# Two-layer decoder trunk on one core: token lists by indirect DMA, a second weight unit in halves, reordered convolution taps, norms by halves

## The chip, the cores and the metric

The kernel runs on one core of a Trainium2 chip. The metric is the device time of one execution in microseconds (us); the time before is the median of three runs. Five engines run beside each other from queues of their own: TensorE (PE, matrix products), VectorE (DVE), ScalarE (ACT), GpSimd (POOL) and SyncE (SP, which here only issues transfers). They meet at semaphores, written in the kernel by hand.

## The reference, cut to what matters

```python
for l in range(2):                                   # x: 256 tokens x 1024
    z = x @ w_in[l]                                  # 9 groups of 256 columns
    y = concat(pool(z0), short_conv(z1, z2, z3), diff_attention(z4, z5, z6), conformer_conv(z7, z8))
    x = layer_norm(ALPHA * x + y @ w_o[l])
    if l == 0: f = (silu(x @ wg) * (x @ wu)) @ wd    # dense, 2816 wide
    else:      f = top-2-of-8 routed swiglu          # 8 experts, each 3584 wide
    x = layer_norm(ALPHA * x + f)
```

The Conformer convolution has 31 taps per channel. In the routed part each token goes to its two best experts, with softmax weights over the two.

## The kernel before, in words

**Products.** Every weight matrix comes in as a sequence of *units* of 128x2048 float32 (1 MB), into seven slots `raw`. ScalarE rounds a unit to its high part (`w_hi`, L716 or L731), VectorE subtracts to get its low part (`w_lo`, L974 or L986), and TensorE makes three products per tile (`product`, L1463 to L1465: high by high, high by low, low by high). Three slots hold split units. In the routed layer units are split and used in halves, called *parts* (128x1024, six products of 512 columns each); six parts of each expert are subtracted by GpSimd (L624), the first of them part 9 of an item. TensorE waits for a part's low half, ScalarE for the part six places back to have been used, and SP for the raw slot seven units back.

**Layers.** `project` makes the nine groups of the input projection (Z0 to Z8 below; `Z_ORDER`). Between them VectorE has, in an order written by hand: the rope of the queries and keys (`rope`, at groups 3 and 4), the score maxima (`score_rows`, at 5 and 6), the mixing of the two attention maps (`mix_maps`, at 6 and 7), the subtraction of later units (`lo_of_unit`) and a number of convolution taps after each group (`Z_TAPS`: 0, 6, 8, 4, 8, 6, 2, 4, 0; the other 24 follow later). TensorE makes the second scores only once ScalarE has the exponentials of the first, and transposes the second probabilities (`transpose_probs`, L1542) once `mix_maps` is through; ScalarE then copies them (`aT_out`) and TensorE attends (`attend`, L1551).

**Norms.** `layer_norm` on VectorE works by 128-token tiles t: statistics of both 512-wide halves out of the accumulators in `bank[4]` to `bank[7]`, normalization, x ready. TensorE transposes x, ScalarE copies (`hi_of_x`), VectorE subtracts (`lo_of_x`, L1004) for four quarters, and only then the next product begins. Unused TensorE time there is filled with small products on a spare tile (`keep_busy`, L1470).

**Start.** SP issues x, the first unit in four parts, two more units, then in `load_small` the table of constants (857 KB) and nine small tables, and after them the next units.

**Routed layer.** VectorE turns the router's logits into ranks and into `slot_of[token, expert]`, the place that a token has in its expert's list. Experts are worked through as *items* (eight, and up to three more where an expert has over 128 tokens). The first item's tokens are picked by a product with a one-hot matrix; later items need a list of token numbers `tok_idx[:, item]`. It is made so: GpSimd compares a row of numbers with `slot_of` for 10 items and 2 token tiles (L645), TensorE multiplies the 20 resulting one-hot tiles with the token numbers (L1835), and VectorE turns the sums into integers (L1380):

```python
for j in range(1, MAX_ITEMS):
    for t in range(TT):
        ins = nc.gpsimd.tensor_scalar(hot_b[:, j - 1, t, :], c("iota"), slot_of[:, t, j:j + 1], None, ALU.is_equal)
ins.then_inc(hot_b_ready, 1)
```

These 20 products stand in TensorE's queue between the first item's products u0 and g1 (four parts); VectorE waits for them ahead of the item loop. GpSimd then works out, for each token, the rows of `y_store` at which the outputs of its two experts will lie (L654 to L666), and enters its own item loop: copy the item's list to `cur_idx`, gather the rows of x (`xg`, L629), then its six subtractions. The gathered rows are needed towards the end of the item. `y_rows` are gathered in the last item.

Of the kernel before, what the change touches and what calls it, by code (L numbers as in the profile page):

```python
# [7 lines left out]
F32 = mybir.dt.float32  # L8
F32R = mybir.dt.float32r
BF16 = mybir.dt.bfloat16  # L10
# [220 lines left out]
def hybrid_trunk(nc, consts, x, positions, w_in, w_o, pool_w, pool_scale, sconv_w, diff_lambda, diff_subln_g,  # L231
                 conf_dw, conf_ln_g, conf_ln_b, ln1_g, ln1_b, ln2_g, ln2_b, ffn_wg, ffn_wu, ffn_wd,
                 router_w, moe_wg, moe_wu, moe_wd, out):
    with ExitStack() as ctx:
# [44 lines left out]
        row_idx = sb("row_idx", [P, TT, 2], I32)  # L279
        row_gate = sb("row_gate", [P, TT, 2])  # L280
# [71 lines left out]
        tokens_b = work[:, 6216:6217].bitcast(BF16)  # L352
        xg = w(6224, 1024)
        y_rows = w(7248, 4096).rearrange("p (t j n) -> p t j n", t=TT, j=2)
        hot_b = work[:, 7248:7248 + 10 * TT * 64].bitcast(BF16).rearrange("p (i t s) -> p i t s", i=10, t=TT)
# [8 lines left out]
        x_rows = nc.dram_tensor("x_rows", (SEQ + MAX_ITEMS, D), F32).ap()  # L364
        y_store = nc.dram_tensor("y_store", (MAX_ITEMS + 1, P, D), F32).ap()
# [3 lines left out]
        first_hi, first_lo = sem("first_hi"), sem("first_lo")  # L369
        w_hi_ready, w_lo_ready, w_used = sem("w_hi_ready"), sem("w_lo_ready"), sem("w_used")  # L370
# [21 lines left out]
        h_hi_ready, h_lo_ready, ffn_psum = sem("h_hi_ready"), sem("h_lo_ready"), sem("ffn_psum")  # L392
        x32_ready, x32_last, logits_psum, logits_off, logits_exp = sem("x32_ready"), sem("x32_last"), sem("logits_psum"), sem("logits_off"), sem("logits_exp")
# [7 lines left out]
        hot_b_ready, idx_psum, idx_ready, idx_set = sem("hot_b_ready"), sem("idx_psum"), sem("idx_ready"), sem("idx_set")  # L401
# [94 lines left out]
        def _(sp):  # L496
            def load_small():

                first = CONST_AT["first"][1]
                sp.dma_start(cst[:, first:], consts[:, first:]).then_inc(consts_loaded, 16)  # L500
                sp.dma_start(rows[R_DW:R_DW + 62], conf_dw.rearrange("l j (h c) -> (j h) l c", h=2)).then_inc(rows_loaded, 16)
                sp.dma_start(rows[R_SW:R_SW + 6], sconv_w.rearrange("l j (h c) -> (j h) l c", h=2)).then_inc(rows_loaded, 16)
                for r, m in ((R_PS, pool_scale), (R_LG, conf_ln_g), (R_LB, conf_ln_b)):
                    sp.dma_start(rows[r:r + 2], m.rearrange("l (h c) -> h l c", h=2)).then_inc(rows_loaded, 16)
                for b in range(2):
                    sp.dma_start(rows[R_SG:R_SG + 1, :, 64 * b:64 * b + 64], diff_subln_g.rearrange("(a l) n -> a l n", a=1)).then_inc(rows_loaded, 16)
# [1396 lines left out]
```

## Time and profile before

| | |
|---|---|
| median of 3 runs | 1402.28 us (1401.6 to 1402.3) |
| profiled execution | 1401.31 us, of which 1399.5 us are the span from the first to the last instruction |
| TensorE clock, mean granted | 0.993 of full speed |
| TensorE, VectorE, ScalarE, GpSimd busy | 98%, 83%, 68%, 14% of the span |
| HBM traffic | 311 GB/s over the span |

Stretches of the span: to 118 us the first layer's mixers, to 307 us the dense layer, to 418 us the second layer's mixers, to 431 us routing, from there the items of about 118 us each. Times in the profile are us from the span's start. A row of instructions gives start, duration, engine, line, operation, output and inputs, and in brackets how long the engine was idle before and who released it. "Landing" is the end of a transfer, counted from its issue.

### The profile page before, as it was taken

To read this page: it belongs to the slowest core of one execution; us is meant where nothing else is said; L and a number is where in the kernel's file an instruction comes from. 1 tells how busy PE (TensorE), PEld (TensorE's weight loads), DVE (VectorE), ACT (ScalarE), POOL (GpSimd) and SP (SyncE) were. 2 spreads that over 40 slices of the span, in tenths; PEclk is the share of its full clock that TensorE was granted. 3 is DMA by queue.
4 is the path that set the end of the run, shared out by engine and by line. 5 is a ranking of instruction groups with operands and counts; after the bars stand their busy time and mean duration, and the time that the engine had idled before them with its cause. 6 is when DMAs were issued, how large, how long until landed. Compare 5 with 4: busy or idle time off the path is not lost.

```text
span 1399.5 us, 20517 instructions
## 1 busy us (share of the span) xinstructions
PE 1364.8 (98%) x7138; PEld 1145.3 (82%) x7138; DVE 1158.1 (83%) x1162; ACT 944.8 (68%) x972; POOL 195.4 (14%) x137
## 2 busy tenths in 40 slices
PE   8999999999998999999999999999999999999996
PEld 7867999989856788888888888888888888888884
DVE  6976444467968799899998989998999988999997
ACT  5433333343526688887888888788888888888883
POOL 1000000000016512013012112201211120120100
PEclk9999999999999999999999999999999999999999
DMA  9806655556248899999999999999999999999991
GB/s 307 306 30 214 207 181 181 182 160 201 91 151 344 287 388 384 386 383 371 395 372 373 390 369 393 369 400 380 374 388 370 378 391 374 390 364 385 381 403 62
DMA packets 154139, 435.76 MB, mean 311 GB/s; under 512 B 8268, under 2 KB 49888, under 8 KB 154091
## 3 DMA queue, kind: packets, MB, share of 16 engines
q1 hardware_dynamic: 149914, 421.62, 81.6%
q0 software_dynamic: 2736, 9.09, 1.7%
q10 hardware_dynamic: 1440, 4.40, 1.0%
q8 instruction: 31, 0.51, 0.2%
q14 instruction: 18, 0.14, 0.0%
HBM read 426.65 MB, written 8.43 MB: 311 GB/s over the span
## 4 chain that ended last, share of the span: by engine, by line
PE 88%; DVE 5%; POOL 2%; SPq 1%; issue 1%; DMA 1%; ACT 1%; DVEq 0%
PE pair L1463 27%; PE pair L1465 27%; PE pair L1464 27%; PE pair L1613 2%; POOL work L645 2%; PE pair L1797 2%; DMA raw<-in_w_in_dram 1%; DVE w_lo L986 1%; PE pair L1562 1%; DVE work L1049 1%; DVE w_lo L974 0%; SPq L522 0%; PE pair L1845 0%; DVE xs L1025 0%; DVE stats L1019 0%
## 5 line engine op out<-in xcount | busy, mean ns | idle before, releaser
L986 DVE TENSOR_TENSOR w_lo<-raw,w_hi 128x1024 fp32r<-128x1024 f32 x630 | 785.0, 1287 | 46.6 <-ACT w_hi L731 22.2
L731 ACT ACTIVATE w_hi<-raw 128x1024 fp32r<-128x1024 f32 x672 | 708.9, 1061 | 168.1 <-PE pair L1465 164.4
L1463 PE MATMUL pair<-w_hi,a_hi 128*128 128x512 f32 (+1 forms) x944 | 368.2, 390 | 0.1
L1465 PE MATMUL pair<-w_hi,a_lo 128*128 128x512 f32 (+1 forms) x944 | 364.9, 387 | 0.0
L1464 PE MATMUL pair<-w_lo,a_hi 128*128 128x512 f32 (+1 forms) x944 | 364.6, 386 | 0.0
L624 POOL TENSOR_TENSOR w_lo<-raw,w_hi 128x1024 fp32r<-128x1024 f32 x42 | 119.9, 2856 | 645.2 <-ACT w_hi L731 645.2
L1463 PE MATMUL pair<-w_hi,h_hi 128*128 128x512 f32 x536 | 209.4, 391 | 0.3 <-DVE h_lo L1373 0.3
L1464 PE MATMUL pair<-w_lo,h_hi 128*128 128x512 f32 x536 | 208.7, 389 | 0.0
L1465 PE MATMUL pair<-w_hi,h_lo 128*128 128x512 f32 x536 | 208.6, 389 | 0.0
L1465 PEld LDWEIGHTS pair<-w_hi,a_lo 128*128 128x128 f32 x944 | 177.8, 188 | 36.1
L1463 PEld LDWEIGHTS pair<-w_hi,a_hi 128*128 128x128 f32 x944 | 177.8, 188 | 35.0 <-issue 0.5
L1464 PEld LDWEIGHTS pair<-w_lo,a_hi 128*128 128x128 f32 x944 | 177.9, 188 | 34.6
L974 DVE TENSOR_TENSOR w_lo<-raw,w_hi 128x2048 fp32r<-128x2048 f32 x52 | 118.9, 2289 | 84.9 <-ACT w_hi L716 84.8
L1463 PE MATMUL pair<-a_hi,w_hi 128*128 128x256 f32 x608 | 174.5, 287 | 3.6 <-DVE a_lo L1004 2.3
L1464 PE MATMUL pair<-a_lo,w_hi 128*128 128x256 f32 x608 | 172.0, 283 | 0.0
L1465 PE MATMUL pair<-a_hi,w_lo 128*128 128x256 f32 x608 | 172.0, 283 | 0.0
L716 ACT ACTIVATE w_hi<-raw 128x2048 fp32r<-128x2048 f32 x52 | 99.4, 1911 | 72.5 <-PE pair L1465 63.1
L1463 PEld LDWEIGHTS pair<-a_hi,w_hi 128*128 128x128 f32 x608 | 116.6, 192 | 7.4 <-DVE a_lo L1004 3.8
L1463 PEld LDWEIGHTS pair<-w_hi,h_hi 128*128 128x128 f32 x536 | 100.7, 188 | 21.0 <-issue 0.7
L1465 PEld LDWEIGHTS pair<-w_hi,h_lo 128*128 128x128 f32 x536 | 100.6, 188 | 21.0
L1464 PEld LDWEIGHTS pair<-a_lo,w_hi 128*128 128x128 f32 x608 | 116.6, 192 | 1.3 <-issue 1.0
L1464 PEld LDWEIGHTS pair<-w_lo,h_hi 128*128 128x128 f32 x536 | 100.7, 188 | 20.3
(222 smaller groups left out, 887.7 us busy)
## 6 DMA issues: line engine op xcount, KB each, us to landing
raw<-in_moe_wg_dram SPq DMA_DIRECT2D x112, 1024.0 KB, 7.5
raw<-in_moe_wu_dram SPq DMA_DIRECT2D x112, 1024.0 KB, 7.2
raw<-in_moe_wd_dram SPq DMA_DIRECT2D x112, 1024.0 KB, 7.5
raw<-in_w_in_dram SPq DMA_DIRECT2D x17, 1024.0 KB, 5.5
raw<-in_ffn_wg_dram SPq DMA_DIRECT2D x11, 1024.0 KB, 5.4
raw<-in_ffn_wu_dram SPq DMA_DIRECT2D x11, 1024.0 KB, 5.4
raw<-in_ffn_wd_dram SPq DMA_DIRECT2D x11, 1024.0 KB, 5.2
raw<-in_w_o_dram SPq DMA_DIRECT2D x8, 1024.0 KB, 8.7
```

The lines of the kernel that those rows point to most:

```text
L624: nc.gpsimd.tensor_tensor(w_lo[:, slot, half], raw[:, n % RAW_SLOTS, half], w_hi[:, slot, half].bitcast(F32), ALU.subtract).then_inc(w_lo_ ...
L645: ins = nc.gpsimd.tensor_scalar(hot_b[:, j - 1, t, :], c("iota"), slot_of[:, t, j:j + 1], None, ALU.is_equal)
L716: nc.scalar.activation(w_hi[:, split_slot(n), :], raw[:, n % RAW_SLOTS, :], ACT.Copy).then_inc(w_hi_ready, 1)
L731: nc.scalar.activation(w_hi[:, split_slot(n), half], raw[:, n % RAW_SLOTS, half], ACT.Copy).then_inc(w_hi_ready, 1)
L974: nc.vector.tensor_tensor(w_lo[:, s, :], raw[:, n % RAW_SLOTS, :], w_hi[:, s, :].bitcast(F32), ALU.subtract).then_inc(w_lo_ready, 1)
L986: nc.vector.tensor_tensor(w_lo[:, slot, half], raw[:, n % RAW_SLOTS, half], w_hi[:, slot, half].bitcast(F32), ALU.subtract).then_inc(w_lo_ ...
L1049: ins = nc.vector.scalar_tensor_tensor(conf_acc[:, h, :], window, tap, conf_acc[:, h, :], ALU.mult, ALU.add)
L1463: nc.tensor.matmul(target, s_hi, m_hi, start=first, stop=False)
L1464: nc.tensor.matmul(target, s_hi, m_lo, start=False, stop=False)
L1465: return nc.tensor.matmul(target, s_lo, m_hi, start=False, stop=last)
L1613: last = nc.tensor.matmul(bank[4 + 2 * t + h][:], y32[:, 2 * pair + k, t * P:(t + 1) * P], rows_[:, k, 512 * h:512 * h + 512], start=False ...
L1797: last_ = nc.tensor.transpose(t_pair[:, f * P:(f + 1) * P], m_h[:, f * P:(f + 1) * P], ident)
```

## The change

1. **Token lists.** The comparisons, the 20 products and the conversion go. A table `tok_table` in HBM is filled with a neutral number at the start. GpSimd's row computation (L654 to L666) runs directly after routing, without three of its steps; VectorE turns it into row numbers `slot_row` ahead of the item loop; GpSimd scatters the token numbers (4 bytes each) into `tok_table` with four indirect DMAs, waits for all, and then fetches each item's list from the table with a DMA in place of the copy. The clipping of unused rows moves to VectorE, in the last item.
2. **Start.** The second unit is split in halves on ScalarE and VectorE, with TensorE waiting for each. The small tables are issued by GpSimd after the first part of the first unit has landed, the constants by SP ahead of the sixth unit. Two conversions of constants move from group 0 to group 3 on VectorE.
3. **Taps.** In the first layer `Z_TAPS` becomes 0, 6, 8, 4, 0, 14, 2, 4, 0: eight taps move from before the first score maxima to after them.
4. **Norms and first products.** The last accumulation of tile 1 is ordered so that its left half ends first, and its statistics wait for that half alone. The quarters are subtracted in the order 0, 2, 1, 3, and TensorE begins the next product with the first ones it needs.

```diff
@@ SP @@
-                if n == SPLIT_SLOTS:
-                    load_small()
+                if n == 2 * SPLIT_SLOTS - 1:
+                    sp.dma_start(cst[:, first:], consts[:, first:]).then_inc(consts_loaded, 16)
@@ GpSimd, start @@
+            step(nc.gpsimd.memset(tok_idx[:], SEQ))
             step(nc.gpsimd.memset(pool_mat[:], 0.0))
+            pool.wait_ge(first_unit[0], 16)
+            pool.dma_start(rows[R_DW:R_DW + 62], ...)
...
+            pool.dma_start(router_raw[:], router_w[0].rearrange("(k p) e -> p k e", p=P)).then_inc(router_loaded, 16)
             pool.wait_ge(z_ready, 1)
...
+            pool.dma_start(tok_table.rearrange("(p i) a -> p (i a)", p=P), tok_idx[:]).then_inc(table_filled, 16)
@@ GpSimd, experts @@
                 pool.wait_ge(routed, 1)
-                step(nc.gpsimd.tensor_copy(tokens_b, c("tokens")))
-                for j in range(1, MAX_ITEMS):
-                    for t in range(TT):
-                        ins = nc.gpsimd.tensor_scalar(hot_b[:, j - 1, t, :], c("iota"), slot_of[:, t, j:j + 1], None, ALU.is_equal)
-                ins.then_inc(hot_b_ready, 1)
...
-                pool.wait_ge(idx_ready, 1)
+                pool.wait_ge(table_filled, 16)
+                pool.wait_ge(tokens_ready, 1)
+                pool.wait_ge(picks_ready, 2)
+                for t in range(TT):
+                    for j in range(2):
+                        nc.gpsimd.indirect_dma_start(tok_table[:, :], bass.IndirectOffsetOnAxis(ap=slot_row[:, t, j:j + 1], axis=0),
+                                                     tok_int[:, t:t + 1], None,
+                                                     bounds_check=(MAX_ITEMS + 1) * P - 1).then_inc(table_written, 16)
+                pool.wait_ge(table_written, 16 * 2 * TT)
                 pool.wait_ge(x_stored, X_STORES)
                 last = pool.value_load(item_int[0:1, 13:14], min_val=NE - 1, max_val=MAX_ITEMS - 1)
                 with pool.Fori(0, last) as item:
                     pool.wait_ge(item_psum, item + 1)
-                    nc.gpsimd.tensor_copy(cur_idx[:], tok_idx[:, bass.ds(item, 1)]).then_inc(idx_set, 1)
-                    pool.wait_ge(idx_set, item + 1)
+                    list_ = pool.snap(item)
+                    pool.dma_start(cur_idx[:], tok_table[2 * P:, :].rearrange("(i p) a -> i p a", p=P)[bass.ds(list_, 1)].rearrange("i p a -> p (i a)")).then_inc(idx_loaded, 16)
+                    pool.wait_ge(idx_loaded, item * 16 + 16)
                     gather_rows(cur_idx[:, 0:1], x_rows[:, :], xg, item + SEQ, xg_loaded)
@@ VectorE @@
-            Z_TAPS = (0, 6, 8, 4, 8, 6, 2, 4, 0)
+            Z_TAPS = ((0, 6, 8, 4, 0, 14, 2, 4, 0), (0, 6, 8, 4, 8, 6, 2, 4, 0))
...
+                    for p, (ready, done) in enumerate(((second_hi, second_lo), (w_hi_ready, w_lo_ready))):
+                        part = slice(UNIT // 2 * p, UNIT // 2 * (p + 1))
+                        dve.wait_ge(ready, p + 1)
+                        nc.vector.tensor_tensor(w_lo[:, 1, part], raw[:, 1, part], w_hi[:, 1, part].bitcast(F32), ALU.subtract).then_inc(done, 1)
...
-                    lo_of_x(2)
+                    lo_of_x(2, (0, 2, 1, 3))
...
+                    if l == 0 and i == 3:
+                        dve.wait_ge(consts_loaded, 16)
+                        nc.vector.tensor_copy(ident_b[:], ident)
+                        nc.vector.tensor_copy(causal_b[:], c("causal")).then_inc(tables_ready, 1)
...
+                    elif h == 0:
+                        dve.wait_ge(left_psum, 2)
...
+            nc.vector.tensor_scalar(tok_int, c("tokens"), float(SEQ), None, ALU.add).then_inc(tokens_ready, 1)
...
-            dve.wait_ge(idx_psum, 1)
-            nc.vector.tensor_scalar(tok_idx[:, 0:MAX_ITEMS - 1], t_pair[:, 1:MAX_ITEMS], float(SEQ), None, ALU.add).then_inc(idx_ready, 1)
+            dve.wait_ge(picks_ready, 1)
+            nc.vector.tensor_reduce(row_gate[:], row_gates, AX_X, ALU.add)
+            step(nc.vector.tensor_reduce(row_f, row_pick, AX_X, ALU.add))
+            nc.vector.tensor_copy(slot_row[:], row_f).then_inc(picks_ready, 1)
@@ TensorE @@
+                        if i == 0 and h == 0 and k == 0:
+                            pe.wait_ge(xt_lo, 4 * (2 * l) + (3, 2)[l])
+                        if i == 0 and h == 0 and k == KT // 2:
+                            pe.wait_ge(xt_lo, 4 * (2 * l + 1))
...
-            pe.wait_ge(hot_b_ready, 1)
-            for j in range(1, MAX_ITEMS):
-                for t in range(TT):
-                    ins_ = nc.tensor.matmul(t_pair[:, j:j + 1], hot_b[:, j - 1, t, :], tokens_b[:, t:t + 1], start=(t == 0), stop=(t == TT - 1))
-            ins_.then_inc(idx_psum, 1)
             pe.wait_ge(mg_act, 1)
             gate_up(LEAD, "g", 1, MOE_UNIT, 0, 0)
-            pe.wait_ge(idx_ready, 1)
```

## Rows read from the trace of the kernel before

**Rows 1.** The page's first part: busy us of each engine, share, count.
```profile
PE 1364.8 (98%) x7138; PEld 1145.3 (82%) x7138; DVE 1158.1 (83%) x1162; ACT 944.8 (68%) x972; POOL 195.4 (14%) x137
```
**Rows 2.** Waits on TensorE: who for whom, us in total, times, longest.
```profile
PE pair L1835 <- POOL work L645: 8.4, 1, 8.4
PE pair L1528 <- ACT work L769: 2.7, 1, 2.7
...
PE pair L1463 <- DVE w_lo L974: 1.2, 1, 1.2
```
**Rows 3.** The chain that ended last, around 450 us: start, us, what.
```profile
432.24 24.95 POOL work L645 x20
457.23 0.69 PE pair L1835 x20
...
461.94 0.23 PE pair L1464
...
470.56 0.88 PE pair L1797 x8
```
**Rows 4.** Windows: busy us of PE, PEld, DVE, ACT, POOL, clock, DMA share, GB/s.
```profile
58.50:61.50 3.00, 2.53 (x12) 1.10 (x16) 2.93 (x10) 2.61 (x4) 0.00 (x0) 0.50 0.76 221
...
451.00:451.50 0.50, 0.00 (x0) 0.00 (x0) 0.00 (x0) 0.00 (x0) 0.50 (x2) 0.52 1.03 410
...
461.00:461.50 0.50, 0.50 (x3) 0.43 (x2) 0.46 (x1) 0.50 (x1) 0.50 (x1) 0.74 0.00 0
```
**Rows 5.** GpSimd's timeline from 457 us on.
```profile
457.26 0.24 POOL L654 TENSOR_SCALAR work<-work 128x8 f32<-128x8 f32 x1
...
464.94 1.28 POOL L666 TENSOR_TENSOR work<-work,gate_of 128x32 f32<-128x32 f32 x1
...
467.27 1.27 POOL L629 DMA_INDIRECT work<-x_rows,cur_idx  x1 [0.92 <-POOL cur_idx L673]
472.75 2.41 POOL L624 TENSOR_TENSOR w_lo<-raw,w_hi 128x1024 fp32r<-128x1024 f32 x1 [4.21 <-ACT w_hi L731]
483.51 3.49 POOL L624 TENSOR_TENSOR w_lo<-raw,w_hi 128x1024 fp32r<-128x1024 f32 x1 [8.35 <-ACT w_hi L731]
```
**Rows 6.** VectorE's timeline from 449 us on.
```profile
449.69 1.20 DVE L1367 TENSOR_TENSOR work<-work,pair 128x1024 f32<-128x1024 f32 x1
...
459.07 2.38 DVE L986 TENSOR_TENSOR w_lo<-raw,w_hi 128x1024 fp32r<-128x1024 f32 x2 [0.94 <-issue]
```
**Rows 7.** Transfers: issues with KB each and median us to landing.
```profile
pool_mat<-in_pool_w_dram POOLq DMA_DIRECT2D x8, 16.0 KB, 5.7
...
router_raw<-in_router_w_dram SPq DMA_DIRECT2D x1, 32.0 KB, 4.1
```
**Rows 8.** All indirect gathers (L629), and the last four on GpSimd's timeline.
```profile
DMA to landing us min/median/max: 6.9/8.9/12.3
...
1320.65 1.50 POOL L629 DMA_INDIRECT work<-y_store,row_idx  x1 [67.92 <-DMA y_store<-work]
...
1325.12 1.05 POOL L629 DMA_INDIRECT work<-y_store,row_idx  x1 [0.30 <-issue]
```
**Rows 9.** Timelines of VectorE and TensorE in the first layer.
```profile
28.39 0.28 DVE L1193 CAST causal_b<-cst 128x256 bf16<-128x256 f32 x1
...
35.87 2.29 DVE L974 TENSOR_TENSOR w_lo<-raw,w_hi 128x2048 fp32r<-128x2048 f32 x1 [1.07 <-ACT w_hi L716]
...
71.20 1.67 DVE L1122 SCALAR_TENSOR_TENSOR work<-work,row_inv 128x256 f32<-128x256 f32 x4
...
76.77 2.00 PE L1551 MATMUL pair<-work 128*128 128x64 f32 x16 [0.37 <-ACT work L777]
```
**Rows 10.** Timelines of VectorE and TensorE at the norm after the dense layer.
```profile
307.35 1.29 DVE L1019 BATCH_NORM_STATS2 stats<-pair 128x6 f32<-128x512 f32 x2 [0.94 <-PE pair L1465]
...
311.70 2.48 DVE L1004 TENSOR_TENSOR a_lo<-pair,a_hi 128x512 fp32r<-128x512 f32 x4
...
314.23 0.39 PE L1463 MATMUL pair<-a_hi,w_hi 128*128 128x256 f32 x1 [0.86 <-DVE a_lo L1004]
```

More of the change, by code:

```diff
@@ L496, in _ @@
         def _(sp):
[L497 to L506, printed above, removed]
-                sp.dma_start(a_mix[:, 0:DEPTH * 128], diff_lambda.rearrange("l a n -> (l a n)").partition_broadcast(P)).then_inc(lam_loaded, 16)
-                sp.dma_start(router_raw[:], router_w[0].rearrange("(k p) e -> p k e", p=P)).then_inc(router_loaded, 16)
+            first = CONST_AT["first"][1]
             for t in range(TT):
@@ L792, in _ @@
                         hi_of_first(p)
-                    units[0] = 1
-                    hi_of_unit(2)
+                    act.wait_ge(raw_loaded[1], 16)
+                    for p, done in enumerate((second_hi, w_hi_ready)):
+                        part = slice(UNIT // 2 * p, UNIT // 2 * (p + 1))
+                        nc.scalar.activation(w_hi[:, 1, part], raw[:, 1, part], ACT.Copy).then_inc(done, 1)
+                    units[0] = 2
+                    hi_of_unit(1)
                 else:
@@ L1497, in project @@
                     m_hi, m_lo = split_pair(0, KT)
+                elif l == 0 and i == 1:
+                    units[0] = 2
+                    m_hi, m_lo = split_pair(1, KT)
                 else:
@@ L1567, in down_tile @@
                 tokens = slice(t * P, (t + 1) * P)
-                for k in range(2):
-                    for h in range(2):
-                        half = slice(512 * h, 512 * h + 512)
+                for h in range(2):
+                    half = slice(512 * h, 512 * h + 512)
+                    for k in range(2):
                         last = product(bank[4 + 2 * t + h][:], (hi[:, k0 + k, tokens], lo[:, k0 + k, tokens]),
                                        (m_hi[:, k, half], m_lo[:, k, half]), first and k == 0, final and k == 1)
+                    if final and t == 1 and h == 0:
+                        last.then_inc(left_psum, 1)
                 return last
@@ L1610, in mix_plain @@
                 rows_ = tiles(raw[:, u % RAW_SLOTS, :], 2)
[L1611 to L1612 removed]
+                for h in range(2):
+                    for k in range(2):
                         last = nc.tensor.matmul(bank[4 + 2 * t + h][:], y32[:, 2 * pair + k, t * P:(t + 1) * P],
                                                 rows_[:, k, 512 * h:512 * h + 512], start=False, stop=(n == NWO - 1 and k == 1))
+                    if t == 1 and n == NWO - 1 and h == 0:
+                        last.then_inc(left_psum, 1)
                 if t == 1:
```

60 lines of the change are left out of this document (33 added, 27 removed).

## The prediction

> **What bounds the kernel.** First the page's busy shares: TensorE is busy for 1364.8 of 1399.5 us [rows 1], so a change pays only where it shortens one of TensorE's waits, or a stretch at a lower clock. I therefore went to the waits on TensorE next. One stands out: 8.4 us for GpSimd's comparisons; the next are 2.7 us for the exponentials of the first layer and 1.2 us for the second unit's low half [rows 2]. The chain of waits shows the first in place: 20 comparisons take GpSimd from 432.2 to 457.2 us, TensorE having stopped 8.4 us before that end, at 448.8; then come the 20 small products, 0.7 us [rows 3]. The windows add what the waits hide: the granted clock falls to 0.5 (1.2 of 2.4 GHz) 2.2 us after TensorE has stopped, and is back only at about 461.2, so that 3.3 us of real work after the small products ran at half speed and cost 1.65 us more. After the 2.7 us wait it was low from 58.5 to 61.5 too [rows 4].
>
> **Part 1, what the lists give back.** 8.4 + 0.7 + 1.65 = 10.8 us. The transposition that stood at 470.56 [rows 3] would come at 459.8.
>
> **Part 1, what they cost.** GpSimd's row computation takes 9.0 us from L654 to L666 [rows 5], with three steps more than it will have. Begun at 431 instead of 457 it ends by 440, beside the first item's products: nothing. VectorE reads it after its product at 449.69, which ends at 450.9 [rows 6]. Three operations on at most 32 columns are new there; the smallest row near is 0.24 us for 8 columns on GpSimd [rows 5], so 0.6 us: `slot_row` at 451.5. Then, as before, 0.94 us of issue [rows 6] and the first subtraction of the items (half of 2.38 us), ready at 453.6. TensorE has four parts from 448.8 on, each six products of 0.23 us [rows 3], so 1.37 us: it wants that part at 454.3. VectorE is just in time.
>
> GpSimd is not. What is queued on it behind the scatters is the list's fetch, the gather and then its first subtraction, part 9. The four indirect DMAs begin at 451.5; the four gathers at the end start 1.5 us apart [rows 8], which puts the last at 456.0. A small transfer's landing is the disputed price. The scatter of 128 words to HBM is nowhere in this trace. Nearest are 16 KB pieces issued by GpSimd under a full load of weights, 5.7 us, with 4.1 us for 32 KB from SP below [rows 7] and the gathers of 512 KB above, 6.9 to 12.3 us with a median of 8.9 [rows 8]. I take 5.7 for scatter and fetch alike, since bytes matter little in both and the queue is the same. All has landed at 461.7, the list at 467.4; the gather is issued after 0.92 + 1.27 us, at 469.6; the subtraction takes 2.4 us (3.5 at worst) [rows 5] and ends at 472.0. TensorE wants part 9 after the transposition (459.8 + 0.9) and five parts (6.85): at 467.5. So a new wait of 4.5 us takes the place of the old one, past the 2.2 us after which the clock fell, and with 1.6 us for the half clock it costs 6.1. Net of part 1: 10.8 - 6.1 = 4.7 us. Behind that wait the raw slot of the same unit comes free late for SP, and so the unit seven places on; TensorE has another seven units' worth of parts before it needs that one, which covers a landing. Later items repeat the fetch, but GpSimd mostly idles there between its subtractions, and the rows of x are wanted only at the end of an item: nothing, and with the cover gone one landing per item.
>
> On landing times the trace and a rule differ. The row says 5.7 us for 16 KB [rows 7]. The Trainium skill (DMA: Bandwidth & Descriptors, Anatomy of one DMA) puts a fixed 2 us on a transfer from GpSimd plus its bytes at 436 GB/s. By that, scatter and fetch would be through at 460 us, an estimate, and the new wait would vanish, which is the first rival below; by the row it stands.
>
> VectorE's addition of a constant ahead of the ranks lies on the routing path: 0.1 us lost. The clipping in the last item replaces two reductions there: zero.
>
> **Parts 2 and 3, the first layer.** TensorE stops for 1.2 us at the second unit and 2.7 us at the second scores [rows 2], and ran 3 us at half clock after that [rows 4], together 1.2 + 2.7 + 1.5 = 5.4 us. Both waits would go: halves let the unit's low part be ready when the first product ends, and without eight taps ahead of them the maxima come 3 us sooner. But VectorE has no gap from 35.87, where it had waited for a late unit, to the end of the map mixing at 72.9 [rows 9]. The same 28 taps lie in that stretch either way, and a conversion of 0.28 us and a smaller one move into it. So the mixing ends at 73.4, and TensorE, some 5 us earlier at that point, waits there instead. The gain is what lies after it: the copy of the gated short convolution (0.7), ScalarE's copy (0.6) and the transposed maps (1.1) give attention at 75.8 instead of 76.77 [rows 9]: 1.0 us. The clock falls in the new wait (loss up to 1) and the late unit may land up to 1.8 us sooner, the small tables no longer holding SP up; I let these cancel. Bounds: -0.5 and +3. The small tables are wanted after the second product, some 14 us after GpSimd begins to issue them; ten issues and one landing of 5.7 us [rows 7] fit if an issue takes under 0.8 us. If not, TensorE waits there.
>
> **Part 4, norms.** After the dense layer VectorE waits 0.94 us for tile 1 and then makes two statistics in 1.29 us [rows 10]. With the left half ready earlier, one statistic moves into the wait: 0.65 us. The four quarters' subtractions take 2.48 us and TensorE begins after all four, at 314.23; beginning after two saves 1.2 us, less 0.3 because ScalarE's copy of quarter 2 is then the later one: 0.9. Sum 1.55. The fill products end before that, and the remaining quarters are there when wanted. At the other two norms VectorE comes to tile 1 after TensorE has finished it: nothing.
>
> **Sum.** 4.7 - 0.1 + 1.0 + 1.55 = 7.15 us off. The profiled execution took 1401.31 us, 1.8 more than its span, so 1394.2 for its like; the median is 1.0 above it: 1395.2 us. The items from 480 us on, most of the time, don't change.
>
> **Rivals.**
> *Short landings.* With 4.1 us each [rows 7] part 9 is ready at 468.8, the wait is 1.3 us and the clock holds: part 1 gives 9.5, the whole 12 us, 1390.3; with no wait at all 13.2, 1389.1. For it: a few hundred bytes are less than 32 KB. Against: the queue is GpSimd's, whose smallest showed 5.7. Chance 0.23.
> *Middling landings.* With 8.9 us each [rows 8] the wait is 4.5 + 6.4 = 10.9, with the clock 12.5, and the whole gains 0.7: 1401.6, no change that a measurement of this kernel (0.2%, 2.8 us) can tell. Chance 0.13.
> *Long landings, the other side.* Both as long as the longest gather, 12.3 us [rows 8]: list at 480.6, part 9 at 486.3 with the slower subtraction, wait 18.8, cost 20.4: 7.1 us slower, 1409.4. It decides from about 10.5 us each. Against it: that row moved 512 KB behind others. Chance 0.10. The Trainium skill (SBUF — State Buffer, Who interferes with whom) has a rule on this side: GpSimd can't write its descriptors while VectorE holds the shared ports in a two-port mode. The issues of 1.0 to 1.5 us [rows 8] beside a busy VectorE show little of it.
> *VectorE not the bound in the first layer.* Then 5.4 in place of 1.0: 1390.8. Chance 0.08.
> The forecast keeps 0.46. Faster by over 0.2%: 0.46 + 0.23 + 0.08 = 0.77; within 0.2% 0.13; slower 0.10. The range goes from the no-wait case with a little of the first layer's bound, 1388.5, to the middling case, 1402.
>
> **What would show it.** In the new trace: no wait near 449 us; TensorE waiting for GpSimd's L624 near 467 us for 4 to 5 us with the clock at 0.5 after it; scatter landings of 5 to 7 us; a wait at the transposition of the second probabilities near 70 us in place of the one at 56; the next layer's first product 1.5 us sooner after the norm. It is wrong if the landings are outside 4.5 to 8 us, or if VectorE's stretch from 36 to 73 us moves as a whole.

## The result, and the profile after

The changed kernel takes 1405.56 us (median of 16 runs, 1403.41 to 1409.88), the kernel before in the same sessions 1401.57 (16 runs, 1400.34 to 1402.82): a ratio of 1.0028, 95% interval 1.0021 to 1.0034. It is slower, by 4 us. I had forecast 7 us faster, with 0.10 for slower; the time lies outside my range too.

The profiled execution took 1405.12 us, its span is 1403.4. First the page's busy shares, to be held against [rows 1]:

```profile
PE 1365.7 (97%) x7118; PEld 1147.1 (82%) x7118; DVE 1157.9 (83%) x1166; ACT 945.0 (67%) x973; POOL 184.8 (13%) x128
```

TensorE has 20 instructions fewer and is no less busy; GpSimd lost 10.6 us of work. So the 3.9 us more of span are idle time and clock. The waits on TensorE, as in [rows 2]:

```profile
PE pair L1480 <- POOL w_lo L627: 14.9, 1, 14.9
...
PE pair L1554 <- issue: 2.2, 1, 2.2
...
PE pair L1568 <- DVE work L1129: 1.4, 1, 1.4
```

The wait for the comparisons is gone, and one for GpSimd's subtraction of 14.9 us has come. In the first layer the old waits of 2.7 and 1.2 us are gone, and two new ones stand in their place, 2.2 us before 50.34 and 1.4 us before 74.44. GpSimd's timeline shows what is late (scatters L667, fetch L676, gather L632, subtraction L627):

```profile
450.42 2.19 POOL L667 DMA_INDIRECT tok_table<-work,slot_row  x1 [9.30 <-issue]
452.90 1.82 POOL L667 DMA_INDIRECT tok_table<-work,slot_row  x1 [0.30 <-issue]
455.03 1.94 POOL L667 DMA_INDIRECT tok_table<-work,slot_row  x1 [0.30 <-issue]
457.27 1.97 POOL L667 DMA_INDIRECT tok_table<-work,slot_row  x1 [0.30 <-issue]
472.41 0.60 POOL L676 DMA_DIRECT2D cur_idx<-tok_table  x1 [13.17 <-issue]
477.21 1.08 POOL L632 DMA_INDIRECT work<-x_rows,cur_idx  x1 [4.20 <-DMA cur_idx<-tok_table]
478.31 2.36 POOL L627 TENSOR_TENSOR w_lo<-raw,w_hi 128x1024 fp32r<-128x1024 f32 x1
```

The landing times of the four scatters, and the two transfers as the chain that ended last has them (start, us, what):

```profile
DMA to landing us min/median/max: 8.0/10.9/13.4
```

```profile
457.27 13.45 DMA tok_table<-work,slot_row
470.74 0.50 POOLq L672
...
472.41 3.95 DMA cur_idx<-tok_table
```

Windows of the same stretch (busy us of PE, PEld, DVE, ACT, POOL, granted clock, DMA share, GB/s):

```profile
450.00:457.00 7.00, 7.00 (x33) 5.79 (x32) 6.64 (x6) 5.59 (x7) 5.95 (x3) 1.00 1.05 389
457.00:463.00 6.00, 6.00 (x33) 5.03 (x32) 5.46 (x6) 5.62 (x6) 1.97 (x1) 1.00 0.88 94
463.00:467.00 4.00, 2.87 (x13) 2.06 (x11) 3.98 (x5) 3.25 (x4) 0.00 (x0) 1.00 0.82 299
467.00:472.00 5.00, 0.00 (x0) 0.00 (x0) 1.22 (x1) 0.00 (x0) 0.00 (x0) 0.81 1.16 149
472.00:480.00 8.00, 0.00 (x0) 0.00 (x0) 0.00 (x0) 0.00 (x0) 3.38 (x3) 0.50 0.42 151
```

Read the last two columns together: from 457 to 463 us, with the scatters under way, the DMA engines are 88% busy in the mean and yet move 94 GB/s, where most slices of the page's routed layer have 370 to 400. The loss is not even: before 457, with three scatters already issued, the rate was 389. TensorE stops at 465.87 and goes on at 480.73, the last 10 us of it at clock 0.5, and its first 2.8 us of work too.

The sum of the two traces: the wait went from 8.4 + 0.7 of products + 1.65 of clock = 10.8 [rows 2 to 4] to 14.9 + 1.4 = 16.3, which is +5.5. The first layer gave 0.1 (TensorE attends at 76.68 instead of 76.77 [rows 9]), the norm after the dense layer 1.8, the routing lost 0.35. Together +3.95, of 3.9 measured.

### The profile page after: what moved, and what is told of

Read it like the earlier page. It is cut to its first block, busy times and chain, and to the rows that moved or that the text cites. A ratio compares the mean times of both kernels' runs of the same rounds, so it can differ in the third digit from the quotient of the medians.

```text
span 1403.4 us, 20486 instructions
## 1 busy us (share of the span) xinstructions
PE 1365.7 (97%) x7118; PEld 1147.1 (82%) x7118; DVE 1157.9 (83%) x1166; ACT 945.0 (67%) x973; POOL 184.8 (13%) x128
## 4 chain that ended last, share of the span: by engine, by line
PE 89%; DVE 6%; DMA 2%; issue 2%; ACT 1%; POOL 1%; POOLq 0%; DVEq 0%; SPq 0%; ACTq 0%
PE pair L1480 27%; PE pair L1482 27%; PE pair L1481 27%; PE pair L1641 2%; PE pair L1827 2%; DVE w_lo L993 1%; DMA tok_table<-work,slot_row 1%; PE pair L1588 1%; DMA raw<-in_w_in_dram 0%; DVE work L1056 0%; PE pair L1487 0%; PE pair L1869 0%; PE pair L1503 0%; DVE w_lo L981 0%; DVE xs L1032 0%
## 5 line engine op out<-in xcount | busy, mean ns | idle before, releaser
L1480 PE MATMUL pair<-w_hi,a_hi 128*128 128x512 f32 (+1 forms) x944 | 368.1, 390 | 15.0 <-POOL w_lo L627 14.9
L1480 PEld LDWEIGHTS pair<-w_hi,a_hi 128*128 128x128 f32 x944 | 177.8, 188 | 50.3 <-POOL w_lo L627 15.3
L627 POOL TENSOR_TENSOR w_lo<-raw,w_hi 128x1024 fp32r<-128x1024 f32 x42 | 119.8, 2852 | 606.1 <-ACT w_hi L734 606.1
```

The lines of the kernel that those rows point to most:

```text
L627: nc.gpsimd.tensor_tensor(w_lo[:, slot, half], raw[:, n % RAW_SLOTS, half], w_hi[:, slot, half].bitcast(F32), ALU.subtract).then_inc(w_lo_ ...
L1480: nc.tensor.matmul(target, s_hi, m_hi, start=first, stop=False)
```

## The experiments

**The parts alone.** First the changed kernel without part 1, and part 1 alone.

```diff
-nc.gpsimd.indirect_dma_start(tok_table[:, :], ...)      # and all of part 1
+nc.gpsimd.tensor_scalar(hot_b[:, j - 1, t, :], c("iota"), slot_of[:, t, j:j + 1], None, ALU.is_equal)
```

> The changed kernel with part 1 undone: lists by comparisons and products as before, parts 2 to 4 kept. Theory A (the new lists alone lose, the rest gains a little): the norm's 1.5 us and at most 0.5 us of the first layer stay, so 1.5 to 2 us under the kernel before, that is 5 to 6 us under the changed kernel; the 8.4 us wait for the comparisons is back. Rival B (the first layer's reordering is what loses): slower than the kernel before.

Measured: 1399.68 us (11 runs) beside 1401.70, ratio 0.9989 (0.9981 to 0.9998).

> The kernel before with part 1 alone. Theory A: 5 to 6 us slower than before, with a wait of about 15 us of TensorE for GpSimd's first subtraction. Rival B: no slower than before, 0 to -5 us.

The edit is the reverse: the kernel before, with part 1 of the change and nothing else. Measured: 1407.05 us (5 runs), ratio 1.0040 (1.0027 to 1.0053). Its largest waits on TensorE:

```profile
PE pair L1469 <- POOL w_lo L628: 13.8, 1, 13.8
PE pair L1534 <- ACT work L773: 2.7, 1, 2.7
```

So the lists alone cost 5.4 us, and the rest of the change together gains 2.0. The loss is part 1's. (The two together give 3.4 of the 4.0 us; the difference is within the intervals.)

**GpSimd's order.** In the changed kernel GpSimd's first subtraction of an item stands behind the wait for the scatters, the fetch and the gather. Here the first two subtractions come first; nothing else differs.

```diff
-pool.wait_ge(table_written, 16 * 2 * TT)
 with pool.Fori(0, last) as item:
-    pool.wait_ge(item_psum, item + 1)
-    pool.dma_start(cur_idx[:], ...)          # and its wait, and gather_rows(...)
     for part, (_, unit, s) in enumerate(parts_of(BODY)):
         if by_pool(BODY, unit, s):
             lo_by_pool(BODY, part, item)
+            done += 1
+            if done == 2:
+                pool.wait_ge(item_psum, item + 1)
+                pool.wait_ge(table_written, 16 * 2 * TT)
+                pool.dma_start(cur_idx[:], ...)      # its wait, gather_rows(...)
```

> The changed kernel, with GpSimd doing its first two subtractions of an item ahead of the wait for the scatters, the list's fetch and the gather. Theory A (the price is only that GpSimd's subtraction is queued behind the scatters' landing): the wait of 14.9 us vanishes and with it 1.6 us of half clock, so 16 us under the changed kernel, near 1389. Rival C (the scatters also starve the weight loads, whose rate fell to 50 GB/s in the changed kernel beside them): a wait of TensorE for weights of 3 us or more takes its place, and the gain is under 12 us.

Measured: 1393.02 us (6 runs, 1389.86 to 1393.96), ratio 0.9934 (0.9921 to 0.9946). The scatters still land in 7.0, 9.0 and 11.9 us (least, median, longest). GpSimd's timeline:

```profile
461.07 1.96 POOL L667 DMA_INDIRECT tok_table<-work,slot_row  x1 [0.30 <-issue]
464.13 2.60 POOL L627 TENSOR_TENSOR w_lo<-raw,w_hi 128x1024 fp32r<-128x1024 f32 x1 [1.10 <-ACT w_hi L737]
474.92 3.48 POOL L627 TENSOR_TENSOR w_lo<-raw,w_hi 128x1024 fp32r<-128x1024 f32 x1 [8.19 <-ACT w_hi L737]
478.35 0.62 POOL L682 DMA_DIRECT2D cur_idx<-tok_table  x1
```

and two of its windows:

```profile
461.00:465.00 4.00, 4.00 (x24) 3.38 (x23) 3.46 (x5) 3.62 (x5) 2.83 (x2) 1.00 1.04 101
...
470.00:475.00 5.00, 5.00 (x24) 4.14 (x23) 4.71 (x6) 3.95 (x4) 0.08 (x1) 1.00 0.79 115
```

The weights are held back as before, at 101 and 115 GB/s, and TensorE is busy all the time: the seven raw slots cover that. What cost time was GpSimd's queue behind the scatters. The gain of 12.5 us instead of the whole 16.3 of wait and clock is explained by the first layer, which in this profile ran 3.8 us longer (see the taps below). Two of the six runs, at 1389.9 and 1390.2 us, are 15.5 us below the changed kernel.

**Small transfers by themselves.** This bench and the next two leave the whole computation out.

```diff
+for k in range(4):
+    nc.gpsimd.indirect_dma_start(t_adj[:, :], IndirectOffsetOnAxis(idx[:, k:k + 1]), words[:, k:k + 1], None)
+pool.wait_ge(done, ...)      # then mixed words, 512 B rows, plain writes, gathers; again beside a weight stream
```

> Not the computation: a small kernel that measures small transfers by themselves and writes zeros as its output. Groups of four transfers of 128 elements each from GpSimd, each group waited for: scatters of 4 bytes to neighbouring words (one alone, then four), of 4 bytes to mixed words, of 512 bytes to mixed rows, plain writes of 4 bytes a row, gathers of 4 bytes; first with nothing else moving, then mixed scatters, 512-byte scatters, plain writes and gathers again beside a stream of 1 MB weight loads. Theory D (a 4-byte write to HBM is slow by itself): four scatters take over 10 us to land in the quiet, the 512-byte ones much less. Rival E (only the queueing behind weight loads is slow): all land in 2 to 4 us in the quiet and in 10 us or more beside the stream. Rival F (any small element is slow, written or read): gathers of 4 bytes as slow as scatters.

Measured, from the start of the last of four to the moment all have landed, with quiet queues: neighbouring words 9.1 us, the same number of words in mixed places 2.9, 512 B rows in mixed places 2.5, plain writes of neighbouring words 8.0 after their last issue, gathers of mixed words 2.4. Beside the weight stream: mixed words 7.6, 512 B rows 6.0, plain writes 11.9 after their issue, gathers 5.9. One scatter of neighbouring words alone took 9.3. ("Mixed" are random places among 1024 words.) None of the three expectations came as written. It is neither the number of transfers nor the kind of issue, but where the words lie, and load adds 3.5 to 4.7 us to each kind that was run both ways. In the kernel the tokens of one expert have neighbouring rows in the table.

**How far apart.**

```diff
+groups: rows r = 128k + p; the same shuffled; 4r; 16r; 128r; rows of a random routing (2 of 8 experts)
```

> A bench by itself, which leaves the whole computation out: six groups of four scatters of 128 four-byte words each, every group waited for, first on quiet queues, then beside a stream of weight loads. The groups write neighbouring words, the same words shuffled among 128, words 16 bytes apart, 64 bytes apart, 512 bytes apart, and the rows as a random routing gives them (two experts of eight for each of 256 tokens). Theory A (writes to one line of memory wait for each other): neighbouring and shuffled take 9 us from the last issue, 16 bytes apart in between (4 to 6), 64 and 512 bytes apart about 3, and the routed rows 5 to 9, since the tokens of one expert have neighbouring rows. Theory B (the load alone): on quiet queues all six take within 1 us of each other. Theory C (the order of addresses matters, not their distance): shuffled takes as little as 64 bytes apart. Beside the stream each is 2 to 5 us longer.

First scatter of each group on GpSimd's timeline with quiet queues; the bracket is the wait for the group before, counted from the end of its last issue:

```profile
15.44 0.97 POOL L87 DMA_INDIRECT t_adj<-words,idx  x1 [7.08 <-DMA t_adj<-words,idx]
...
26.57 0.97 POOL L92 DMA_INDIRECT t_big<-words,idx  x1 [6.34 <-DMA t_adj<-words,idx]
...
33.31 0.97 POOL L97 DMA_INDIRECT t_big<-words,idx  x1 [1.95 <-DMA t_big<-words,idx]
...
56.10 0.10 POOL L117 MEMSET words<- 128x4 int32 x1 [4.50 <-DMA t_adj<-words,idx]
```

Neighbours 7.1, shuffled neighbours 6.3, words 16 bytes apart 1.95, 64 bytes apart 1.95, 512 bytes the same (1.94), routed rows 4.5. Beside the weight stream the same brackets were 14.6, 14.3, 6.0, 5.7, 5.9 and 10.7 us. Order hardly matters, distance does, and 16 bytes are enough (8 weren't tried), where the expectation had something in between. The routed rows are the kernel's own pattern: beside the stream they took 11.7 us from the start of the last scatter, against 13.45 in the kernel. Two windows of the stream, one inside the shuffled neighbours and one inside the words 16 bytes apart (busy POOL, granted clock, DMA share, GB/s):

```profile
90.00:98.00 8.00, 0.31 (x1) 1.00 1.02 196
...
109.00:115.00 6.00, 0.40 (x1) 1.00 1.01 402
```

The DMA engines are equally busy and move half: while neighbouring words are written, the stream slows down too. The Trainium skill (DMA: Bandwidth & Descriptors, Specifications) says that below 512 B a transfer becomes a read-modify-write. The trace agrees in so far as neighbouring 4-byte words hold each other up and words 16 bytes apart don't; that it is this mechanism no run here shows, and small size alone is no price, since 4-byte words 16 bytes apart leave the stream at 402 GB/s.

**Words 64 bytes apart in the kernel.**

```diff
+PITCH = 16                                    # the table has MAX_ITEMS + 1 lists of 128 * PITCH words
-pool.dma_start(tok_table..., tok_idx[:])      # the fill of the table, at 25.6 us
+pool.dma_start(tok_table..., tok_idx[:]...)   # the same, now at 86.2 us
-nc.vector.tensor_copy(slot_row[:], row_f)
+nc.vector.tensor_scalar(slot_row[:], row_f, float(PITCH), None, ALU.mult)
-pool.dma_start(cur_idx[:], tok_table[...]...[bass.ds(list_, 1)])
+pool.dma_start(cur_idx[:], tok_table[...]...[bass.ds(list_, 1), :, 0:1])     # every 16th word
```

> The changed kernel with one thing altered: the words of the token table in DRAM stand 64 bytes apart instead of 4. So the rows that DVE computes are multiplied by 16, the fetch of a list takes 128 words 64 bytes apart, and the fill of the table is moved to about 84 us, where the queues are quiet. Theory A: the small writes of one scatter fall on neighbouring words and wait for each other in memory. In the bench, four scatters to neighbouring words took 9.1 us from the last issue until everything had landed (8.14 of it after the issue ended), four to mixed words 2.9. Then the four scatters land in 6 to 8 us here instead of 13.4, GpSimd's subtraction starts 6 to 7 us sooner, TensorE's wait at the first routed item falls from 14.9 to about 8, and the time is 1397 to 1400 us, against 1405.6 for the changed kernel. Theory B: the scatters are late because they share the DMA engines with the weights, whatever words they write; then they land in 12 to 14 us as before and the time is 1404 to 1407 us. The fetch could be dearer, since its 128 words are now separate pieces; a fetch of 5 to 6 us instead of 4 takes 1 to 2 us back.

Measured: 1397.51 us (8 runs, six from 1396.58 to 1397.95 and two at 1400.8 and 1401.1), ratio 0.9976 (0.9965 to 0.9986), 8.0 us below the changed kernel. GpSimd from the last scatter to the subtraction, and the scatters' landing:

```profile
457.05 1.97 POOL L666 DMA_INDIRECT tok_table<-work,slot_row  x1 [0.30 <-issue]
465.37 0.61 POOL L675 DMA_DIRECT2D cur_idx<-tok_table  x1 [6.35 <-issue]
468.06 1.08 POOL L631 DMA_INDIRECT work<-x_rows,cur_idx  x1 [2.08 <-DMA cur_idx<-tok_table]
469.17 2.36 POOL L626 TENSOR_TENSOR w_lo<-raw,w_hi 128x1024 fp32r<-128x1024 f32 x1
```

```profile
DMA to landing us min/median/max: 5.9/6.6/7.0
```

```profile
PE pair L1482 <- POOL w_lo L626: 5.9, 1, 5.9
```

```profile
457.00:461.00 4.00, 4.00 (x24) 3.39 (x23) 3.44 (x5) 3.62 (x5) 1.97 (x1) 1.00 1.02 366
```

The last landing falls from 13.45 to 6.6 us and the wait from 14.9 to 5.9. The fetch, 128 separate words now, falls from 3.95 to 1.85 us. The DMA engines were 15% busy during it, and 61% in the changed kernel; that this is the reason no run shows. In the window the weights run at 366 GB/s, where the changed kernel had 94. So the neighbouring words are the cause of the long landing, in the kernel as in the bench; the moved fill is over some 360 us before the first scatter.

**Why the scatters start 2.3 us apart.** The benches have 1.28, with VectorE idle.

```diff
+for m in range(10): nc.vector.tensor_tensor(vo[:, m, :], va[:], vc[:], ALU.subtract)   # then copy, product, maximum
```

> A bench by itself, which leaves the whole computation out: four scatters of 128 words 64 bytes apart, five times over: VectorE idle; then beside ten VectorE instructions of 128x1024 float32 each: subtractions of two tensors, copies, products with a constant, and maxima over a row. In the kernel the scatters took 1.82 to 2.17 us each on GpSimd and started 2.3 us apart, in the earlier benches, with VectorE idle, 0.97 and 1.28. Theory A: GpSimd's part of a scatter is slowed by whatever VectorE does with two inputs or at its fast rate, so the subtractions bring it to 1.8 to 2.2 and the idle case stays at 0.97; a maximum over a row (one input) leaves it at 0.97. Theory B: it is the load on the DMA queues that slows it; then all five groups stay at 0.97. Theory C: copies and products with a constant hold it off until they end, and a scatter then takes 2 us or more beside them but not beside the subtractions.

```profile
6.10 0.97 POOL L77 DMA_INDIRECT t_big<-words,idx  x1 [0.30 <-issue]
...
11.06 11.44 DVE L100 TENSOR_TENSOR vo<-va,vc 128x1024 f32<-128x1024 f32 x10 [7.14 <-POOL words L88]
...
15.71 1.97 POOL L77 DMA_INDIRECT t_big<-words,idx  x1 [0.30 <-issue]
...
22.55 6.58 DVE L102 COPY vo<-va 128x1024 f32<-128x1024 f32 x10
...
25.01 1.04 POOL L77 DMA_INDIRECT t_big<-words,idx  x1 [0.30 <-issue]
```

VectorE idle 0.97 us; beside subtractions of two tensors 1.97; beside copies or products with a constant 1.04 (the first scatter of these groups 1.3 and 1.5); beside maxima 0.97. In the changed kernel VectorE makes subtractions back to back during the scatters, and they take 1.8 to 2.2 us. The Trainium skill (SBUF — State Buffer, Who interferes with whom) says that a VectorE instruction with two inputs in SBUF contends with a GpSimd instruction that reads SBUF; 1.97 against 0.97 agrees. The same section reports a probe in which such instructions did not stall a DMA and copies did. Here it is the other way round: the subtractions added 1.0 us to a scatter's issue, the copies 0.07 (0.2 to 0.3 to the first), and the measurement decides. The prediction had named the section's rule on two-port modes and read the gathers at 1320 us [rows 8] as showing little of it. VectorE was in subtractions of two tensors then, so that row bears on this other rule: three of the gathers took 1.0 us beside them, where scatters take 1.97.

**Norms alone.** The kernel before with part 4.

```diff
+if i == 0 and h == 0 and k == 0: pe.wait_ge(xt_lo, 4 * (2 * l) + (3, 2)[l])
+if i == 0 and h == 0 and k == KT // 2: pe.wait_ge(xt_lo, 4 * (2 * l + 1))    # and the statistics by halves
```

> The kernel before, with the norms by halves alone. In the changed kernel the stretch from the end of attention to the dense layer's products was 1.8 us shorter than before, and the prediction counted 1.55. So 1399.8 to 1400.3 us beside 1401.6 for the kernel before (ratio 0.9988). A rival: the gain is given back where the later stage waits for something that does not come sooner (weights or the routing); then 1401 to 1402 us.

Measured: 1399.62 us (11 runs), ratio 0.9990 (0.9981 to 0.9999), 2.3 us less. In its profile the next layer's first product stands at 310.89, 3.3 us earlier than before. Of these 1.6 are there already at 117 us, because the clock did not fall in the first layer; 1.8 are the norm's, as in the changed kernel. No later stage waits longer, but 1.0 us is lost again behind the wait for the comparisons: half clock covers 5.4 us of work there (454.6 to 460.0), 3.3 in the kernel before. The wait is the same, 8.4 us, so its price in clock moves by 1 us from run to run.

**Taps alone.** The expectation on record misnames the place: the eight taps are the first layer's, and 0.1 us was not the prediction's figure, which gave start and taps 1.0 together.

```diff
-Z_TAPS = (0, 6, 8, 4, 8, 6, 2, 4, 0)
+Z_TAPS = ((0, 6, 8, 4, 0, 14, 2, 4, 0), (0, 6, 8, 4, 8, 6, 2, 4, 0))
```

> The kernel before, with one part of the change alone: the routed experts' last taps wait for the score maxima. The prediction put this at 0.1 us at most in this place; 1401.0 to 1402.0 us beside 1401.6 for the kernel before. A rival: it is what moved the routing's end earlier by 1.5 us in the changed kernel; then the time is 1400 us.

Measured: 1403.54 us (11 runs, 1400.06 to 1405.62), ratio 1.0007 (0.9997 to 1.0017). The runs fall in two groups, 4 from 1400.1 to 1401.5 and 7 from 1402.6 to 1405.6. The profiled one is of the second:

```profile
PE pair L1542 <- DVE work L1122: 2.6, 1, 2.6
```

```profile
70.00:74.00 4.00, 1.42 (x11) 1.21 (x11) 3.89 (x11) 2.91 (x10) 0.00 (x0) 0.97 0.00 0
74.00:78.00 4.00, 4.00 (x21) 4.00 (x20) 3.97 (x9) 1.76 (x3) 0.00 (x0) 0.50 0.00 0
```

The 2.7 us wait at the second scores has gone, and TensorE waits 2.6 us for the mixed maps instead, as the prediction had it. It then works at clock 0.5 until about 84, and the transposition behind the next norm comes at 120.83 instead of 117.24, 3.6 us later. The changed kernel had 1.4 us there, with the clock at 1.00. The kernel with the late fetch had 2.6 us and the half clock again, in its profile and by their times in four of six runs.

Where the 1.4 and the 2.6 us come from shows earlier in the trace. Both kernels stop for 2.25 us before the scores near 50 us. The changed kernel's clock falls there, the late fetch's doesn't:

```profile
51.00:53.00 2.00, 2.00 (x20) 1.49 (x19) 1.85 (x3) 0.00 (x0) 0.00 (x0) 0.50 1.03 369
```

```profile
51.00:53.00 2.00, 2.00 (x29) 1.88 (x26) 2.00 (x4) 0.00 (x0) 0.00 (x0) 1.00 1.03 372
```

The slower work near 52 only uses up time that TensorE would have waited for VectorE at 74. In all four profiles with the half clock near 52 (the changed kernel, it without part 1, words 64 bytes apart, both repairs) the later wait is 1.1 to 1.4 us and the clock holds; in both with the moved taps and the full clock there (taps alone, late fetch) it is 2.6 us and the clock falls. That is how the profiles differ; what decides the clock near 52 stays open.

**Start alone.** The second unit in halves, the tables' load order and the two conversions, with the taps of before.

```diff
-                if n == SPLIT_SLOTS:
-                    load_small()
+                if n == 2 * SPLIT_SLOTS - 1:
+                    sp.dma_start(cst[:, first:], consts[:, first:]).then_inc(consts_loaded, 16)
+            for p, done in enumerate((second_hi, w_hi_ready)): ...      # halves of the second unit
```

> The kernel before with the first layer's load order and the second unit in halves, and the causal mask's conversions moved, but the taps left where they were. The prediction gave the start and the taps together 1.0 us, all of it behind the mixing of the maps at 72.9. Theory A: VectorE has no gap between 36 and 73 us, so a second unit in halves (a wait of 1.2 us less at 18 us) is spent again behind VectorE; 1400.6 to 1402.0 us beside 1401.9 for the kernel before. Theory B: in the changed kernel the late unit's conversion came 0.9 us later than before (34.78 instead of 33.85), since SP issues the small tables' successors later; if that is the load order's doing it shows here as well, VectorE starts its run without gaps 0.9 us later, the mixing ends near 74, and the time is 1401.9 to 1403. If TensorE then waits over 2.5 us for the mixed maps, the granted clock falls to 0.5 for 10 us, as it did with the taps alone, and the time is 1403 to 1405.

Measured: 1402.35 us (11 runs, 1400.71 to 1404.46) beside 1402.12, ratio 1.0005 (0.9996 to 1.0014): nothing. The late unit's conversion stood at 34.33, later than the 33.85 of before, as in the changed kernel (34.78). With the old load order it stood at 33.63 in the norms alone, 34.70 in the taps alone and 35.50 in the lists alone, so that it is the new order's doing isn't shown.

**Both repairs.** The changed kernel with late fetch and words 64 bytes apart; then the same without parts 2 and 3.

```diff
+late fetch and PITCH = 16 as above, on the changed kernel       # second kernel: start and taps as before
```

> The changed kernel with both repairs: GpSimd's first two subtractions of an item stand ahead of the wait for the scatters, and the words of the table stand 64 bytes apart. Theory A: with the subtractions ahead, the scatters' landing is off the path that sets the end, so the second repair adds nothing that can be seen beyond the state of the first layer: 1389 to 1393 us, and the same as with the first repair alone (1393.0) once the first layer is taken out (the marker at the end of the first attention part stood at 109.0 us there, 105.2 in the changed kernel). Theory B: the scatters also hold back the weight loads (62 to 120 GB/s for some microseconds), so quick scatters give 2 us or more on top, 1387 to 1389.

> The kernel before with the token lists (both repairs: subtractions first, words 64 bytes apart) and the norms by halves, but with its own first layer: no second unit in halves, taps and small tables as before. Theory A: the parts add. Norms alone gave 2.3 us, the lists with both repairs save the 8.4 us of wait, 0.7 us of products and half clock, together 10 to 11: 1388.5 to 1390 us. Theory B: the first layer's changes do pay, and without them the time is 1390 to 1392.

Measured: 1392.13 us (5 runs, 1388.32 to 1392.52), ratio 0.9928 (0.9914 to 0.9941), and 1388.86 us (4 runs, 1388.50 to 1389.45), ratio 0.9911 (0.9895 to 0.9926). The first again has two groups, 1388.3 to 1388.6 and 1392.1 to 1392.5. Against the two groups of the late fetch alone (1389.9 to 1390.2, 1392.9 to 1394.0) the spaced words gave 1.0 to 1.6 us on top, from few runs; where they come from stays open. The second has one group in its four runs. Its longest wait on TensorE is the old one of the first layer; the one for the comparisons, 8.4 us before, has no successor:

```profile
PE pair L1546 <- ACT work L779: 2.5, 1, 2.5
```

```profile
460.00:465.00 5.00, 5.00 (x24) 4.13 (x23) 4.45 (x4) 4.58 (x6) 2.58 (x1) 1.00 1.02 404
```

It is 13 us faster than the kernel before, and 10.8 us faster than the norms alone (11.0 with each against the kernel before of its own session): the 10.8 us that the prediction gave to the lists before their costs.

## Why the prediction was wrong

**What the lists give back: right.** 10.8 us were counted, and the last kernel has them. That the figure fits so closely is in part luck: 1.65 of it is clock, and the same wait cost 2.7 us of clock in the profile of the norms alone.

**What they cost: the step that failed.** The chain of waits was right, down to the instruction that waits: TensorE waits for GpSimd's subtraction of part 9, the clock at 0.5 behind it. The landing time of the scatters was not, and with it the size: 14.9 us of wait instead of 4.5. The new trace runs 1.5 us earlier than the old one, so the prediction's times less 1.5 are to be held against it:

| term | predicted | measured | difference |
|---|---|---|---|
| last scatter starts | 454.5 | 457.27 | +2.8 |
| scatters landed after | 5.7 | 13.45 | +7.75 |
| from there to the fetch's start | 0 | 1.7 | +1.7 |
| fetch landed after | 5.7 | 3.95 | -1.75 |
| gather and what is around it | 2.2 | 1.95 | -0.25 |

Their sum is 10.25 of the 10.4 us that the wait was longer. The failing term is the landing: I took it from 16 KB pieces of plain copies [rows 7] because "bytes matter little", and bytes weren't the question. 128 words of 4 bytes side by side in HBM are a pattern of which the old trace had no row, and none of its rows bounded it: the longest gather of 512 KB, 12.3 us, was still shorter. It had a mechanism that the prediction lacked: neighbouring words hold each other up, and the weights' stream with them. The second term is the spacing, 2.4 of the 2.8 us: four gathers 1.5 us apart were taken for four scatters, which beside VectorE's subtractions start 2.3 apart. The third is GpSimd's own queue work ahead of a transfer (most of it L672, which reads the number of items), left out. The prediction's first sign of being wrong, landings outside 4.5 to 8 us, came.

The rival on the other side (long landings) had named where it decides: 10.5 us for each of two, 21 together. Measured were 13.45 + 3.95 of landing and 2.8 + 1.7 of things unpriced, 21.9. Its chance of 0.10 was too small: a price with no row of its own kind should have left more than that beyond its upper bound. By the Trainium skill's fixed 2 us (DMA: Bandwidth & Descriptors, Anatomy of one DMA) the first rival would have come. In the bench 1.95 us after the end of the issue is what words 16 bytes apart took with quiet queues, so it held there. It did not hold for neighbours (7.1 to 8.1), nor beside the stream (5.7 to 6.7), nor in the kernel (13.45 from the issue's start).

The prediction took the 2.2 us from TensorE's stop to the fall of the clock as the limit of a harmless wait. It isn't fixed: the fall came 2.2 to 4.3 us after the stop in the waits of 8.4 and 14.9 us, and shorter waits in the first layer went both ways (last section).

**Also to be seen in this step.** The row computation's end (441.1) and VectorE's part were covered, as predicted. That no later item would pay for its fetch was right: TensorE has no wait above 0.3 us after 490.

**Routing path:** 0.35 us lost instead of 0.1.

**First layer: 0.1 us instead of 1.0, mechanism right.** VectorE does set the pace. Its timeline, and TensorE's, against [rows 9]:

```profile
36.80 2.29 DVE L981 TENSOR_TENSOR w_lo<-raw,w_hi 128x2048 fp32r<-128x2048 f32 x1 [2.89 <-ACT w_hi L719]
...
42.31 0.29 DVE L1186 CAST causal_b<-cst 128x256 bf16<-128x256 f32 x1
...
72.71 1.67 DVE L1129 SCALAR_TENSOR_TENSOR work<-work,row_inv 128x256 f32<-128x256 f32 x4
...
76.68 2.00 PE L1577 MATMUL pair<-work 128*128 128x64 f32 x16 [0.30 <-ACT work L780]
```

The stretch starts 0.9 us late, because the late unit landed later and not "up to 1.8 us sooner", and with the conversions the mixing ends at 74.4, not 73.4. The wait moved to the transposition at 74.4, four microseconds behind where I put it. Taps alone and start alone gave nothing that can be told from zero, and with the taps the clock may fall behind the new wait, which costs 3.6 us where it does; the prediction allowed 1. The prediction's list of waits also passed over one of 1.5 us before TensorE's first product, at 11.12 in the trace before; it is down to 0.2 and bought nothing either, VectorE setting the pace.

**Norms: 1.8 us against 1.55, right.** Against [rows 10]:

```profile
306.98 0.70 DVE L1026 BATCH_NORM_STATS2 stats<-pair 128x6 f32<-128x512 f32 x1 [0.33 <-PE pair L1482]
...
310.74 2.69 DVE L1011 TENSOR_TENSOR a_lo<-pair,a_hi 128x512 fp32r<-128x512 f32 x4
```

```profile
312.38 0.36 PE L1480 MATMUL pair<-a_hi,w_hi 128*128 128x256 f32 x1
```

One statistic is in the wait, and TensorE begins at 312.38, when two of the four quarters are there, where it had begun at 314.23.

## What to carry to other kernels

A transfer that the trace doesn't contain has to be priced by its access pattern, not by its bytes; where no row has the pattern, measure it, or leave a wide tail on the slow side. Small words that one scatter writes to HBM should lie 16 bytes apart or more. And before an engine's queue gets a wait for a transfer, look what stands behind it there: two subtractions moved ahead of it were worth 12.5 us here, more than the transfer's repair (8.0).

## What the runs showed of the hardware

- Four scatters of 128 four-byte words, from the start of the last one: 8.1 to 9.1 us if the words are neighbours in HBM (7.3 if shuffled), 2.9 if they are 16, 64 or 512 bytes apart; beside a stream of weights about 15.6 (15.3) and 6.6 to 7. Rows as a routing deals them: 5.5 and 11.7.
- Neighbours also cut the stream in the bench from 402 to about 196 GB/s with the DMA engines' share at 1.0: a high DMA share is no proof of bytes moved. In the kernel it fell to 94 GB/s between 457 and 463 us, at a mean share of 0.88.
- GpSimd needs 0.97 us for such a scatter, 1.97 beside VectorE's subtractions of two tensors, 1.04 beside copies.
- The length of a wait alone does not tell what TensorE's granted clock does. It fell to 0.5 after waits of 2.66 us (kernel before, at 59 us), 2.58 and 2.59 (taps alone and late fetch, at 74) and 2.25 (changed kernel, at 50), and stayed at 1.00 after 2.71 (start alone, at 60; lists alone, at 61), 2.26 (late fetch, at 50) and 1.38 (changed kernel, at 74). Where it fell at 74 it stayed at 0.5 for some 10 us and cost 3.6 and 3.8.
- Behind one and the same wait of 8.4 us the clock fell 2.2 us after TensorE had stopped in the kernel before, and 4.3 us after it in the norms alone; the half clock then covered 3.3 and 5.4 us of the work behind the wait.
